# The prologue of a four-layer kernel: input requested behind a small slice of the constants, first norm taken late, bias table made inside the first FFN

## The chip, the cores and the metric

One core of one Trainium2 chip. The metric is device time in microseconds (us) of one execution, as the median of the runs. A profiled execution gives the span, from the first instruction to the last, and its own device time, which is a little longer than the span.

## The reference

The input is `x`, 512 tokens by 1024 features in float32. Two hybrid layers come first, then an even and an odd layer of another kind. A hybrid layer is

```python
x = x + 0.5 * swiglu(rmsnorm(x, ffn1_norm), ffn1_gate, ffn1_up, ffn1_down)
z = rmsnorm(x, mix_norm) @ w_in          # split into the inputs of four mixers
y = concat(y_a, y_b, y_c, y_d) @ w_out
x = x + y
x = x + 0.5 * swiglu(rmsnorm(x, ffn2_norm), ffn2_gate, ffn2_up, ffn2_down)
```

with `swiglu(x, g, u, d) = (silu(x @ g) * (x @ u)) @ d`, hidden width 2816, and `rmsnorm(x, g) = x * rsqrt(mean(x*x) + eps) * g`. Mixer A adds to its logits a learned bias `rel_bias[t5_bucket(distance)]`, a table of 32 buckets by 4 heads; it is first needed far behind the first FFN.

## The kernel before

Everything is kept transposed: `x[:, k, :]` is chunk k (128 features) by 512 tokens, eight chunks. Products are split for precision: a weight unit (128 partitions x 1024 floats, 512 KB) is rounded into `w_hi` by ScalarE (ACT, `split_unit`, L1511) and its rest `w_lo` is formed by VectorE (DVE, `split_rest`, L1984). The activations are split in the same way into `xn_hi` (ACT) and `xn_lo` (DVE, `late_chunk`, L1973). Each product of a chunk then takes three matmuls of 512 columns (L856, L857, L858), so a unit is 24 matmuls. Weight units come through a ring of four slots: the DMA for a unit is issued by SP once the unit four before it was used (`unit_ps`).

Each engine has a program of its own, in a fixed order, and semaphores tie them together. `pe_ffn` runs units 0 and 1 together, chunk by chunk, so that it can begin with the first split chunk, then unit 2, then the mean of squares (`pe_mean`, L851, eight matmuls) for FFNs other than the first, then unit 3, and then the loop over the other gate and up units. With a late norm the products are made from x times the gain, and the factor `1/rms` (`gain_r`) is multiplied in when the results are taken out of PSUM: DVE takes the gate (L1997), ACT applies Silu (L1520), GpSimd (POOL) multiplies by the factor (L2694), DVE takes the up product (L2001) and only then forms `w_lo` of unit 4, for which PE's loop waits. So in every FFN but the first, the factor comes out of ACT (Ln at L1493, Exp at L1495, then a table load for Silu at L1503) while PE works on unit 3.

The prologue: SP requests all constants (`cst`, and the tail `PRO_W` of them, with `flip` and `onehot`, into arena tiles 12 and 13), `rel_bias`, the four blocks of x, the small parameter rows, and the first four weight units. ACT requests the other parameter rows; between those of layer 0 and layer 1 it copies the bias values made by two small matmuls (PE L1398) and writes them to DRAM (L1907); later it reads them back with overlapping strides, 1 MB in all (L1910). PE transposes x (L1405), takes the mean (L851), transposes the rows (L1414), and flips the four bias tiles (L1419), all before the first FFN matmul. DVE copies x out of PSUM (L2626). ACT squares x (L1463), copies the columns (L1916), splits units 0 and 1, computes the factor, makes `xn_hi` (L1498) and copies the bias tiles (L1501).

Of the kernel before, what the change touches and what calls it, by code (L numbers as in the profile page):

```python
# [16 lines left out]
P = 128  # L17
SEQ = 512
# [114 lines left out]
CONST_W = _at  # L133
PRO_W = BIAS_N + P


# [180 lines left out]
def program(nc, I, out):  # L317
    ctx = ExitStack()
    with ctx:
# [66 lines left out]
        ident = C("ident")  # L386
        ROW_BANKS = [5, 6, 7, 3]
        SQ, RT = 22, 30
# [399 lines left out]
        def _(e):  # L788
            sp = Eng(e)
            e.dma_start(cst[:, :], I["consts"][:, 0:CONST_W - PRO_W]).then_inc(consts_in.h, 16)  # L790
            e.dma_start(arena[:, 12:14, :].rearrange("p t c -> p (t c)")[:, 0:PRO_W],
                        I["consts"][:, CONST_W - PRO_W:]).then_inc(relb_in.h, 16)
            e.dma_start(relb[0:32, :], I["rel_bias"]).then_inc(relb_in.h, 16)
            for tb in range(TB):
# [9 lines left out]
            for i, n in enumerate(("s5_a_re_2", "s5_a_im_2")):  # L804
                for q in range(2):
                    e.dma_start(rows[i * SSM_G:(i + 1) * SSM_G, 3, q * SSM_P:(q + 1) * SSM_P], I[n][0]).then_inc(rows_in.h, 16)
            e.dma_start(ldt[64:96, :], I["s5_log_dt_2"][0].unsqueeze(1)).then_inc(ldt_in.h, 16)
            for l in range(DEPTH):
                sp.l = l
                sp_ffn(sp, STAGES["ffn1", l], I["ffn1_gate"][l], I["ffn1_up"][l], I["ffn1_down"][l])  # L810
                e.dma_start(gup[:, :], I["b_gate_up"][l]).then_inc(gup_in.h, 16)
                sp_z(sp, STAGES["in", l], I["w_in"][l].rearrange("(k p) n -> p k n", p=P), l)
                sp_out(sp, STAGES["out", l], None, I["w_out"][l], Y_HYB)
                sp_ffn(sp, STAGES["ffn2", l], I["ffn2_gate"][l], I["ffn2_up"][l],
                       I["ffn2_down"][l])
# [55 lines left out]
        def pe_ffn(pe, st, n, order=tuple(range(KD))):  # L871
# [8 lines left out]
            if n < 3 * DEPTH:  # L880
                pe.e.wait_ge(x_ready.h, n * KD + (2 if n else KD))
            for j, k in enumerate(order):
                pe.e.wait_ge(xn_lo_ready.h, st.splits * KD + j + 1)
                for m in range(2):
                    mm = split_product(pb[2 * m][:, :], st.slot(m), k, xn_hi[:, k, :], xn_lo[:, k, :], j == 0, j == KD - 1)
                    if j == KD - 1:
                        mm.then_inc(unit_ps.h, 1)
            pe.e.wait_ge(x_ready.h, n * KD + KD)
            up_unit(1, 2)
            if n:  # L890
                pe_mean(pe, turn(n))
            up_unit(3, 3)
            with pe.e.Fori(0, NF // 2 - 1) as i:
                for c in range(2):
                    pair = f * NF + 2 * i + c
                    for g, (bank, taken, start) in enumerate(((c, g_scaled, 0), (2 + c, h_full, h_full.start))):
                        m = 4 + 2 * c + g
                        pe.e.wait_ge(u_lo.h, u0 + SLOTS * i + (m + 1))
                        pe.e.wait_ge(taken.h, pair + (start + 1))
                        for k in range(KD):  # L900
                            mm = split_product(pb[bank][:, :], st.slot(m), k, xn_hi[:, k, :], xn_lo[:, k, :], k == 0, k == KD - 1)
                        mm.then_inc(unit_ps.h, 1)
# [487 lines left out]
        def _(e):  # L1390
            pe = Eng(e)

            pe.e.wait_ge(consts_in.h, 16)
            pe.e.wait_ge(relb_in.h, 32)
            pe.e.wait_ge(relb_neg.h, 1)
            half = BIAS_N // 2
            for q in range(2):
                nc.tensor.matmul(pb[6 + q][0:A_HEADS, 0:half], relb[0:33, :], C("onehot")[0:33, q * half:(q + 1) * half],  # L1398
                                 start=True, stop=True).then_inc(pro_ps.h, 1)
            pe.e.wait_ge(token_dma.h, 16 * TB)  # L1400
            for k in range(KD):
# [5 lines left out]
                mm.then_inc(pro_ps.h, 1)  # L1407
            pe.e.wait_ge(pro_sb.h, 2)
            pe_mean(pe, turn(0))
            pe.e.wait_ge(rows_in.h, 16 * N_ROW_DMAS)  # L1410
            pe.e.wait_ge(ldt_row.h, 1)
            pe.e.wait_ge(x_ready.h, KD)
            for i in range(4):
                nc.tensor.transpose(pb[ROW_BANKS[i]][:, 0:P], rows[:, i, :], ident).then_inc(pro_ps.h, 1)  # L1414
            pe.e.wait_ge(pro_sb.h, 2 + 4)
            pe.e.wait_ge(bias_dma.h, 32)
            pe.e.wait_ge(norm_ln.h, turn(0) + 1)
            for h in range(A_HEADS):
                nc.tensor.matmul(pb[4 + h][:, :], C("flip"), arena[:, 8 + h, :], start=True, stop=True).then_inc(pro_ps.h, 1)  # L1419
            for l in range(DEPTH):  # L1420
# [58 lines left out]
        def act_late_norm(act, n, st, g, order=tuple(range(KD))):  # L1479

            if n == 0:
                act_units(act, st, 0, 2)
            else:
                for j, k in enumerate(order):
                    act.e.wait_ge(x_ready.h, n * KD + k + 1)
                    if k < j:
                        act.e.wait_ge(unit_ps.h, st.units)
                    nc.scalar.activation(xn_hi[:, k, :], x[:, k, :], ACT.Identity, scale=g(k)).then_inc(xn_hi_ready.h, 1)
                    nc.scalar.activation(T(SQ + j), x[:, k, :], ACT.Square).then_inc(sq_done.h, 1)
                act_units(act, st, 2, 4)  # L1490
            nc.scalar.preload_act_table_set(LN_EXP)
            act.e.wait_ge(norm_ps.h, turn(n) + 1)
            nc.scalar.activation(gain_r, pb[MEAN_BANK][:, :], ACT.Ln, bias=C("eps")).then_inc(norm_ln.h, 1)  # L1493
            act.e.wait_ge(norm_ln.h, turn(n) + 1)
            nc.scalar.activation(gain_r, gain_r, ACT.Exp, scale=-0.5).then_inc(norm_r.h, 1)  # L1495
            if n == 0:
                for k in range(KD):
                    nc.scalar.activation(xn_hi[:, k, :], x[:, k, :], ACT.Identity, scale=g(k)).then_inc(xn_hi_ready.h, 1)  # L1498
                for h in range(A_HEADS):
                    act.e.wait_ge(pro_ps.h, KD + 4 + 2 + h + 1)  # L1500
                    nc.scalar.activation(bias[:, h, :], pb[4 + h][:, :], ACT.Copy).then_inc(pro_sb.h, 1)  # L1501
                act_units(act, st, 2, 4)
            nc.scalar.preload_act_table(ACT.Silu if st.is_ffn else ACT.Gelu_apprx_tanh)  # L1503
# [378 lines left out]
        def _(e):  # L1882
# [6 lines left out]
            for l in range(DEPTH):  # L1889
                for n, c in LAYER_ROWS:  # L1890
# [7 lines left out]
                    else:  # L1898
                        e.dma_start(rows[r:r + c, 1, :], I[n][l].rearrange("(k p) -> k p", p=P)).then_inc(rows_in.h, 16)
                if l == 0:  # L1900
                    half = BIAS_N // 2
                    bv4 = arena[0:A_HEADS, 20:22, 0:half]
                    for q in range(2):
                        act.e.wait_ge(pro_ps.h, q + 1)
                        nc.scalar.activation(bv4[:, q, :], pb[6 + q][0:A_HEADS, 0:half], ACT.Copy).then_inc(pro_sb.h, 1)
                    act.e.wait_ge(pro_sb.h, 2)
                    e.dma_start(bias_dram.ap().rearrange("h (q n) -> h q n", q=2), bv4).then_inc(bias_dma.h, 16)  # L1907
            act.e.wait_ge(bias_dma.h, 16)

            e.dma_start(arena[:, 8:8 + A_HEADS, :], bass.AP(bias_dram, 0, [[1, P], [BIAS_N, A_HEADS], [1, SEQ]])  # L1910
                        ).then_inc(bias_dma.h, 16)
            act_squares(act, 0)
            act.e.wait_ge(pro_ps.h, 2 + KD + 4)
            for i, (dst, n) in enumerate(((col1, NR1), (col2, NR2), (col3, NR3), (s5col, 3 * SSM_G))):
# [705 lines left out]
        def _(e):  # L2620
# [3 lines left out]
            for k in range(KD):  # L2624
                dve.e.wait_ge(pro_ps.h, 2 + k + 1)
                nc.vector.tensor_copy(x[:, k, :], pb[k % 4][:, :]).then_inc(x_ready.h, 1)  # L2626
            dve.e.wait_ge(rows_zero.h, 1)
            dve.e.wait_ge(ldt_in.h, 16)
            nc.vector.tensor_copy(rows[64:64 + SSM_G, 3, :], ldt[64:96, :].to_broadcast([SSM_G, P])).then_inc(ldt_row.h, 1)
            dve.e.wait_ge(consts_in.h, 16)  # L2630
            dve.e.wait_ge(pro_sb.h, 2 + 4)
            for l in range(DEPTH):
# [11 lines left out]
                if l == 0:  # L2644
                    dve_units(dve, ffn1, 0, 2)
                    for k in range(KD):
                        late_chunk(dve, ffn1, gain("ffn1_norm"), k, k)
                dve_ffn(dve, ffn1, l * 3, z)
                dve_take(dve, ffn1, add_half)
# [37 lines left out]
        def pool_ffn(pool, st, n):  # L2687

            pool_pairs(pool, turn(n), (st.splits + 1) * KD if n else None)
            pool.e.wait_ge(norm_r.h, turn(n) + 1)  # L2690
# [84 lines left out]
        def _(e):  # L2775
            pool = Eng(e)
            nc.gpsimd.memset(rows[:, :, :], 0.0).then_inc(rows_zero.h, 1)
            pool.e.wait_ge(consts_in.h, 16)
            for l in range(DEPTH):
# [47 lines left out]
```

## Time and profile before

| | |
|---|---|
| median of 3 runs | 3483.84 us (3483.67 to 3484.84) |
| profiled execution, its own time | 3482.52 us |
| profiled execution, span | 3480.7 us |
| PE busy | 3359.6 us, 97% of the span |
| first FFN matmul starts | 37.41 us |
| 96 matmuls of 512 columns of the first four units, from there | about 22.3 us |

Times in a timeline are from the start of the span. A row of it is start, duration, engine, line, operation, out<-in, count, and in brackets how long the engine sat idle before it and what ended that; an engine with a q (SPq, ACTq, PEq) is its sequencer, which issues DMAs.

### The profile page before, as it was taken

To read this page: it belongs to the slowest core of one execution; us is meant where nothing else is said; L and a number is where in the kernel's file an instruction comes from. 1 tells how busy PE (TensorE), PEld (TensorE's weight loads), DVE (VectorE), ACT (ScalarE), POOL (GpSimd) and SP (SyncE) were. 2 spreads that over 40 slices of the span, in tenths; PEclk is the share of its full clock that TensorE was granted. 3 is DMA by queue.
4 is the path that set the end of the run, shared out by engine and by line. 5 is a ranking of instruction groups with operands and counts; after the bars stand their busy time and mean duration, and the time that the engine had idled before them with its cause. 6 is when DMAs were issued, how large, how long until landed. Compare 5 with 4: busy or idle time off the path is not lost.

```text
span 3480.7 us, 39701 instructions
## 1 busy us (share of the span) xinstructions
PE 3359.6 (97%) x14384; PEld 2578.8 (74%) x14384; DVE 1595.7 (46%) x2295; ACT 1170.0 (34%) x1726; POOL 411.5 (12%) x285
## 2 busy tenths in 40 slices
PE   7999999999999999999899999999999999899998
PEld 5888775778887788876677888565678886668886
DVE  3332489643323433288834331944343327643322
ACT  4332345432323332245533321214333214543322
POOL 1110002111100110000211100400111003111100
PEclk9999999999999999999999999999999999999999
DMA  4333231033333333332023333440223332223332
GB/s 138 93 94 97 85 79 50 3 89 96 91 96 91 90 96 92 95 79 75 1 64 88 96 92 95 99 76 31 65 86 96 93 94 85 61 79 90 96 94 76
DMA packets 420124, 286.04 MB, mean 82 GB/s; under 512 B 57416, under 2 KB 395180, under 8 KB 419884
## 3 DMA queue, kind: packets, MB, share of 16 engines
q1 hardware_dynamic: 419200, 283.62, 28.5%
q8 instruction: 61, 1.00, 0.1%
q10 hardware_dynamic: 828, 1.13, 0.1%
q14 instruction: 35, 0.29, 0.0%
HBM read 280.24 MB, written 4.47 MB: 82 GB/s over the span
## 4 chain that ended last, share of the span: by engine, by line
PE 90%; DVE 6%; ACT 2%; issue 2%; POOL 0%; DMA 0%; DVEq 0%; ACTq 0%; SPq 0%; POOLq 0%
PE bank L856 26%; PE bank L857 26%; PE bank L858 25%; PE bank L851 1%; PE bank L1147 1%; PE bank L1146 1%; PE bank L1165 1%; PE bank L1261 1%; PE bank L1267 1%; PE bank L1384 1%; DVE small L2257 1%; PE bank L996 0%; PE bank L998 0%; PE bank L997 0%; PE bank L1348 0%
## 5 line engine op out<-in xcount | busy, mean ns | idle before, releaser
L858 PE MATMUL bank<-xn_lo,w_hi 128*128 128x512 f32 x2800 | 1097.5, 392 | 0.0
L856 PE MATMUL bank<-xn_hi,w_hi 128*128 128x512 f32 x2496 | 1000.2, 401 | 42.8 <-DVE xn_lo L1973 20.1
L1984 DVE TENSOR_TENSOR w_lo<-wring,w_hi 128x1024 fp32r<-128x1024 f32 x478 | 594.5, 1245 | 926.0 <-ACT w_hi L1511 925.1
L857 PE MATMUL bank<-xn_hi,w_lo 128*128 128x512 f32 x2496 | 989.3, 396 | 0.0
L1511 ACT ACTIVATE w_hi<-wring 128x1024 fp32r<-128x1024 f32 x490 | 517.6, 1059 | 1194.7 <-DMA wring<-in_ffn_down 358.5
L858 PEld LDWEIGHTS bank<-xn_lo,w_hi 128*128 128x128 f32 x2800 | 528.7, 189 | 132.5
L856 PEld LDWEIGHTS bank<-xn_hi,w_hi 128*128 128x128 f32 x2496 | 470.0, 188 | 165.0 <-issue 49.4
L857 PEld LDWEIGHTS bank<-xn_hi,w_lo 128*128 128x128 f32 x2496 | 470.8, 189 | 104.6 <-issue 2.6
L857 PE MATMUL bank<-h_hi,w_lo 128*128 (+1 forms) x1056 | 420.4, 398 | 0.0
L856 PE MATMUL bank<-h_hi,w_hi 128*128 (+1 forms) x1056 | 415.8, 394 | 0.0
L858 PE MATMUL bank<-h_lo,w_hi 128*128 (+1 forms) x1056 | 415.2, 393 | 0.0
L2001 DVE TENSOR_TENSOR arena<-bank,arena 128x512 f32 x132 | 91.3, 692 | 564.7 <-PE bank L858 538.2
L2694 POOL TENSOR_TENSOR arena<-arena,scratch 128x512 f32<-128x512 f32 x132 | 170.0, 1288 | 1255.1 <-ACT arena L1520 1255.1
L856 PEld LDWEIGHTS bank<-h_hi,w_hi 128*128 128x128 f32 x1056 | 198.2, 188 | 50.8
L858 PEld LDWEIGHTS bank<-h_lo,w_hi 128*128 128x128 f32 x1056 | 198.2, 188 | 47.2
L857 PEld LDWEIGHTS bank<-h_hi,w_lo 128*128 128x128 f32 x1056 | 198.2, 188 | 46.6
L2685 POOL TENSOR_TENSOR arena<-arena 128x512 f32<-128x512 f32 x49 | 74.2, 1531 | 1146.3 <-ACT arena L1823 443.4
L1520 ACT ACTIVATE arena<-scratch 128x512 f32<-128x512 f32 x132 | 83.4, 632 | 244.7 <-DVE scratch L1997 244.7
L1524 ACT ACTIVATE h_hi<-arena x132 | 83.6, 633 | 213.7 <-DVE arena L2001 213.7
L856 PE MATMUL bank<-z_hi,w_hi 128*128 128x512 f32 (+1 forms) x304 | 124.2, 408 | 8.3 <-DVE xn_lo L1979 7.4
L857 PE MATMUL bank<-z_hi,w_lo 128*128 128x512 f32 (+1 forms) x304 | 121.7, 400 | 0.0
L1997 DVE TENSOR_TENSOR scratch<-bank,scratch 128x512 f32<-128x512 f32 x132 | 90.3, 684 | 58.1 <-ACT scratch L1495 53.0
(382 smaller groups left out, 2913.7 us busy)
## 6 DMA issues: line engine op xcount, KB each, us to landing
wring<-in_ffn_gate SPq DMA_DIRECT2D x88, 512.0 KB, 3.8
wring<-in_ffn_up SPq DMA_DIRECT2D x88, 512.0 KB, 3.8
wring<-in_ffn_down SPq DMA_DIRECT2D x88, 512.0 KB, 3.5
wring<-in_ffn_w_gate SPq DMA_DIRECT2D x44, 512.0 KB, 3.8
wring<-in_ffn_w_up SPq DMA_DIRECT2D x44, 512.0 KB, 3.8
wring<-in_ffn_w_down SPq DMA_DIRECT2D x44, 512.0 KB, 3.5
wring<-in_w_in SPq DMA_DIRECT2D x34, 512.0 KB, 3.7
wring<-in_w_out SPq DMA_DIRECT2D x16, 512.0 KB, 3.6
```

The lines of the kernel that those rows point to most:

```text
L851: mm = nc.tensor.matmul(pb[MEAN_BANK][:, :], C("mean1024"), T(SQ + 2 * j), start=(j == 0), stop=(j == 3))
L856: nc.tensor.matmul(ps, w_hi[:, slot, t, 0:M], hi, start=start, stop=False)
L857: nc.tensor.matmul(ps, w_lo[:, slot, t, 0:M], hi, start=False, stop=False)
L858: return nc.tensor.matmul(ps, w_hi[:, slot, t, 0:M], lo, start=False, stop=stop)
L1511: nc.scalar.activation(w_hi[:, slot, :, :].rearrange("p k c -> p (k c)"), wunit[:, slot, :], ACT.Copy).then_inc(u_hi.h, 1)
L1520: nc.scalar.activation(sg[:, c, :], gate[c], ACT.Silu).then_inc(sg_ready.h, 1)
L1524: nc.scalar.activation(h_hi[:, bass.ds(2 * i + c, 1), :].rearrange("p a c -> p (a c)"), arena[:, bass.ds(2 * i + (H_LO + c), 1), :].rearra ...
L1984: nc.vector.tensor_tensor(w_lo[:, slot, :, :].rearrange("p k c -> p (k c)"), wunit[:, slot, :], w_hi[:, slot, :, :].rearrange("p k c -> p ...
L1997: nc.vector.tensor_tensor(gate[c], pb[c][:, :], gain_r, ALU.mult).then_inc(g_scaled.h, 1)
L2001: nc.vector.tensor_tensor(h, pb[2 + c][:, :], sg[:, c, :], ALU.mult).then_inc(h_full.h, 1)
L2685: nc.gpsimd.tensor_tensor(T(SQ + 2 * j), T(SQ + 2 * j), T(SQ + 2 * j + 1), ALU.add).then_inc(sq_pool.h, 1)
L2694: nc.gpsimd.tensor_tensor(sg[:, c, :], sg[:, c, :], gain_r, ALU.mult).then_inc(sg_scaled.h, 1)
```

## The change

SP requests a first slice of the constants (`FIRST_W`, 384 columns, 192 KB, with `ident` and `mean1024`), then x at once, then the rows, and only then the rest of the constants, the tail and `rel_bias`. PE transposes x, then the rows, then makes the bias values with the two small matmuls; the mean moves behind unit 2 of the first FFN as in the other FFNs, and the four flips stand behind unit 3. ACT issues all its row requests without a stop, splits units 0 and 1, copies the columns, and then per chunk makes `xn_hi` and the square; behind these it copies the bias values and writes them to DRAM, splits units 2 and 3, computes the factor, reads the bias back (1 MB), and copies the four flipped tiles before it loads the table for Silu. POOL waits for all of `xn_lo` before it adds squares. Row banks move to 5, 7, 3, 1.

```diff
@@ SP
-            e.dma_start(cst[:, :], I["consts"][:, 0:CONST_W - PRO_W]).then_inc(consts_in.h, 16)
-            e.dma_start(arena[:, 12:14, :].rearrange("p t c -> p (t c)")[:, 0:PRO_W],
-                        I["consts"][:, CONST_W - PRO_W:]).then_inc(relb_in.h, 16)
-            e.dma_start(relb[0:32, :], I["rel_bias"]).then_inc(relb_in.h, 16)
+            e.dma_start(cst[:, 0:FIRST_W], I["consts"][:, 0:FIRST_W]).then_inc(consts_in.h, 16)
             for tb in range(TB): ...            # x, then the rows, then ldt
+            e.dma_start(cst[:, FIRST_W:], I["consts"][:, FIRST_W:CONST_W - PRO_W]).then_inc(relb_in.h, 16)
+            e.dma_start(arena[:, 12:14, :].rearrange("p t c -> p (t c)")[:, 0:PRO_W],
+                        I["consts"][:, CONST_W - PRO_W:]).then_inc(relb_in.h, 16)
+            e.dma_start(relb[0:32, :], I["rel_bias"]).then_inc(relb_in.h, 16)
@@ pe_ffn
+            if n == 0:
+                pe.e.wait_ge(pro_sb.h, 4)
...
             up_unit(1, 2)
-            if n:
-                pe_mean(pe, turn(n))
+            if n == 0:
+                pe.e.wait_ge(pro_sb.h, 4 + 2)
+            pe_mean(pe, turn(n))
             up_unit(3, 3)
+            if n == 0:
+                pe.e.wait_ge(bias_dma.h, 32)
+                pe.e.wait_ge(norm_ln.h, turn(0) + 1)
+                for h in range(A_HEADS):
+                    nc.tensor.matmul(pb[4 + h][:, :], C("flip"), arena[:, 8 + h, :], start=True, stop=True).then_inc(pro_ps.h, 1)
@@ act_late_norm
-                act_units(act, st, 0, 2)
-            else:
...
+            if n == 0:
+                act.e.wait_ge(pro_sb.h, 4)
+            for j, k in enumerate(order):
+                ... xn_hi of chunk k, square of chunk k
+            if n == 0:
+                ... two copies of the bias values, their write to DRAM
+                act.e.wait_ge(relb_in.h, 48)
+            act_units(act, st, 2, 4)
             nc.scalar.preload_act_table_set(LN_EXP)
             act.e.wait_ge(norm_ps.h, turn(n) + 1)
             ... Ln, Exp
             if n == 0:
-                for k in range(KD):
-                    nc.scalar.activation(xn_hi[:, k, :], x[:, k, :], ACT.Identity, scale=g(k)).then_inc(xn_hi_ready.h, 1)
+                act.e.wait_ge(bias_dma.h, 16)
+                act.e.dma_start(arena[:, 8:8 + A_HEADS, :], bass.AP(bias_dram, 0, [[1, P], [BIAS_N, A_HEADS], [1, SEQ]])
+                                ).then_inc(bias_dma.h, 16)
                 for h in range(A_HEADS):
                     act.e.wait_ge(pro_ps.h, KD + 4 + 2 + h + 1)
                     nc.scalar.activation(bias[:, h, :], pb[4 + h][:, :], ACT.Copy).then_inc(pro_sb.h, 1)
-                act_units(act, st, 2, 4)
             nc.scalar.preload_act_table(ACT.Silu if st.is_ffn else ACT.Gelu_apprx_tanh)
@@ ACT, ahead of the first FFN
-            act_squares(act, 0)
-            act.e.wait_ge(pro_ps.h, 2 + KD + 4)
+            act_units(act, STAGES["ffn1", 0], 0, 2)
+            act.e.wait_ge(pro_ps.h, KD + 4)
             for i, (dst, n) in enumerate(((col1, NR1), (col2, NR2), (col3, NR3), (s5col, 3 * SSM_G))): ...
@@ PE, ahead of the first FFN
-            (two bias matmuls ahead of x; pe_mean and the four flips ahead of the FFN)
+            (two bias matmuls behind the row transposes, waiting for relb_in 48)
@@ pool_ffn
-            pool_pairs(pool, turn(n), (st.splits + 1) * KD if n else None)
+            pool_pairs(pool, turn(n), (st.splits + 1) * KD)
```

## Rows read from the trace of the kernel before

**Rows 1.** The page: span, and the chain by engine.

```profile
span 3480.7 us, 39701 instructions
...
PE 90%; DVE 6%; ACT 2%; issue 2%; POOL 0%; DMA 0%; DVEq 0%; ACTq 0%; SPq 0%; POOLq 0%
```

**Rows 2.** Stretches: length, busy by engine, PE's granted clock, DMA share, GB/s.

```profile
26.00:27.00 1.00, 0.91 (x3) 0.35 (x3) 0.00 (x0) 0.00 (x0) 0.35 (x1) 1.00 0.02 8
...
33.00:34.00 1.00, 1.00 (x2) 0.48 (x2) 0.10 (x1) 1.00 (x3) 0.00 (x0) 0.50 0.00 0
...
50.00:60.00 10.00, 10.00 (x45) 8.08 (x44) 4.26 (x5) 4.33 (x5) 2.59 (x2) 1.00 0.55 154
```

**Rows 3.** Timeline of SP, 0 to 45 us: DMA issues.

```profile
1.20 0.42 SPq L791 DMA_DIRECT2D arena<-in_consts  x1
...
2.13 2.32 SPq L795 DMA_DIRECT2D arena<-in_x  x4
...
9.33 0.50 SPq L807 DMA_DIRECT2D ldt<-in_s_log_dt  x1
...
10.34 4.27 SPq L655 DMA_DIRECT2D wring<-in_ffn_up  x1
```

**Rows 4.** DMA issues, whole span: count, KB each, median us to landing.

```profile
wring<-in_ev_w_in SPq DMA_DIRECT2D x8, 1024.0 KB, 5.8
...
arena<-in_consts SPq DMA_DIRECT2D x1, 384.0 KB, 8.1
```

**Rows 5.** Line 655, issues of 9.87 and 10.34 us: time to landing.

```profile
DMA to landing us min/median/max: 8.3/9.0/9.8
```

**Rows 6.** Timeline of ACT, 0 to 45 us.

```profile
13.59 0.74 ACTq L1895 DMA_DIRECT2D rows<-in_a_q_norm  x2
...
17.46 0.27 ACTq L1897 DMA_DIRECT2D rows<-in_d_k_norm  x1
...
28.01 0.57 ACT L1916 ACTIVATE col<-bank 128x112 f32<-128x112 f32 x3 [3.62 <-PE bank L1414]
...
28.58 2.02 ACT L1511 ACTIVATE w_hi<-wring 128x1024 fp32r<-128x1024 f32 x2
...
38.06 2.02 ACT L1501 ACTIVATE bias<-bank 128x512 f32<-128x512 f32 x4
```

**Rows 7.** The chain that ended last, in order of time: longest pieces.

```profile
12.79 5.58 DMA bias_by_distance<-arena
...
1123.42 3.45 PE bank L851 x8
```

**Rows 8.** Timeline of PE, 0 to 45 us.

```profile
15.07 5.52 PE L1405 MATMUL bank<-cst,arena 128*128 128x128 f32 x32 [2.78 <-DMA arena<-in_x]
...
32.74 5.23 PE L1419 MATMUL bank<-arena 128*128 128x512 f32 x8 [4.77 <-ACT scratch L1493]
37.41 0.80 PE L856 MATMUL bank<-xn_hi,w_hi 128*128 128x512 f32 x1
```

**Rows 9.** Timeline of DVE, 0 to 45 us.

```profile
28.82 0.18 DVE L2634 COPY cur<-col 128x13 f32<-128x13 f32 x1 [6.06 <-ACT s5col L1916]
...
29.69 2.36 DVE L1984 TENSOR_TENSOR w_lo<-wring,w_hi 128x1024 fp32r<-128x1024 f32 x2 [0.44 <-ACT w_hi L1511]
33.90 5.39 DVE L1973 SCALAR_TENSOR_TENSOR xn_lo<-x,col,xn_hi 128x512 fp32r<-128x512 f32 x8 [1.86 <-ACT xn_hi L1498]
```

**Rows 10.** Timeline of ACT in layer 1's first FFN, 1108 to 1142 us.

```profile
1108.25 0.71 ACT L1488 ACTIVATE xn_hi<-x,col 128x512 fp32r<-128x512 f32 x1
...
1109.38 0.71 ACT L1488 ACTIVATE xn_hi<-x,col 128x512 fp32r<-128x512 f32 x1
...
1126.89 0.69 ACT L1493 ACTIVATE scratch<-bank,cst 128x512 f32<-128x512 f32 x1 [11.94 <-PE bank L851]
...
1128.26 1.28 ACT L1503 ACT_TABLE_LOAD   x1
```

**Rows 11.** Timeline of PE in layer 1's first FFN: the loop's first matmul.

```profile
1133.77 0.50 PE L856 MATMUL bank<-xn_hi,w_hi 128*128 128x512 f32 x1 [1.35 <-DVE w_lo L1984]
```

More of the change, by code:

```diff
@@ L134 @@
 PRO_W = BIAS_N + P
+FIRST_W = sum(CONST_COLS["mean1024"])
+assert max(CONST_COLS[_n][0] for _n in ("ident", "mean1024")) < FIRST_W
 ROWS1 = [("ffn1_norm", 2 * KD), ("mix_norm", 2 * KD), ("ffn2_norm", 2 * KD),
@@ L386, in program @@
         ident = C("ident")
-        ROW_BANKS = [5, 6, 7, 3]
+        ROW_BANKS = [5, 7, 3, 1]
         SQ, RT = 22, 30
@@ L1393, in _ @@
             pe.e.wait_ge(consts_in.h, 16)
[L1394 to L1399, printed above, removed]
             pe.e.wait_ge(token_dma.h, 16 * TB)
@@ L1407, in _ @@
                 mm.then_inc(pro_ps.h, 1)
-            pe.e.wait_ge(pro_sb.h, 2)
-            pe_mean(pe, turn(0))
             pe.e.wait_ge(rows_in.h, 16 * N_ROW_DMAS)
@@ L1414, in _ @@
                 nc.tensor.transpose(pb[ROW_BANKS[i]][:, 0:P], rows[:, i, :], ident).then_inc(pro_ps.h, 1)
[L1415 to L1419, printed above, removed]
+            pe.e.wait_ge(relb_in.h, 48)
+            pe.e.wait_ge(relb_neg.h, 1)
+            half = BIAS_N // 2
+            for q in range(2):
+                nc.tensor.matmul(pb[4 + 2 * q][0:A_HEADS, 0:half], relb[0:33, :], C("onehot")[0:33, q * half:(q + 1) * half],
+                                 start=True, stop=True).then_inc(pro_ps.h, 1)
             for l in range(DEPTH):
@@ L1481, in act_late_norm @@
             if n == 0:
-                act_units(act, st, 0, 2)
-            else:
[L1484 to L1487, printed above, removed]
-                    nc.scalar.activation(xn_hi[:, k, :], x[:, k, :], ACT.Identity, scale=g(k)).then_inc(xn_hi_ready.h, 1)
-                    nc.scalar.activation(T(SQ + j), x[:, k, :], ACT.Square).then_inc(sq_done.h, 1)
-                act_units(act, st, 2, 4)
+                act.e.wait_ge(pro_sb.h, 4)
+            for j, k in enumerate(order):
+                act.e.wait_ge(x_ready.h, n * KD + k + 1)
+                if k < j:
+                    act.e.wait_ge(unit_ps.h, st.units)
+                nc.scalar.activation(xn_hi[:, k, :], x[:, k, :], ACT.Identity, scale=g(k)).then_inc(xn_hi_ready.h, 1)
+                nc.scalar.activation(T(SQ + j), x[:, k, :], ACT.Square).then_inc(sq_done.h, 1)
+            if n == 0:
+                half = BIAS_N // 2
+                bv4 = arena[0:A_HEADS, 20:22, 0:half]
+                for q in range(2):
+                    act.e.wait_ge(pro_ps.h, KD + 4 + q + 1)
+                    nc.scalar.activation(bv4[:, q, :], pb[4 + 2 * q][0:A_HEADS, 0:half], ACT.Copy).then_inc(pro_sb.h, 1)
+                act.e.wait_ge(pro_sb.h, 4 + 2)
+                act.e.dma_start(bias_dram.ap().rearrange("h (q n) -> h q n", q=2), bv4).then_inc(bias_dma.h, 16)
+                act.e.wait_ge(relb_in.h, 48)
+            act_units(act, st, 2, 4)
             nc.scalar.preload_act_table_set(LN_EXP)
@@ L1496, in act_late_norm @@
             if n == 0:
-                for k in range(KD):
-                    nc.scalar.activation(xn_hi[:, k, :], x[:, k, :], ACT.Identity, scale=g(k)).then_inc(xn_hi_ready.h, 1)
+                act.e.wait_ge(bias_dma.h, 16)
+                act.e.dma_start(arena[:, 8:8 + A_HEADS, :], bass.AP(bias_dram, 0, [[1, P], [BIAS_N, A_HEADS], [1, SEQ]])
+                                ).then_inc(bias_dma.h, 16)
                 for h in range(A_HEADS):
@@ L1501, in act_late_norm @@
                     nc.scalar.activation(bias[:, h, :], pb[4 + h][:, :], ACT.Copy).then_inc(pro_sb.h, 1)
-                act_units(act, st, 2, 4)
             nc.scalar.preload_act_table(ACT.Silu if st.is_ffn else ACT.Gelu_apprx_tanh)
@@ L1899, in _ @@
                         e.dma_start(rows[r:r + c, 1, :], I[n][l].rearrange("(k p) -> k p", p=P)).then_inc(rows_in.h, 16)
[L1900 to L1911, printed above, removed]
-            act_squares(act, 0)
-            act.e.wait_ge(pro_ps.h, 2 + KD + 4)
+            act_units(act, STAGES["ffn1", 0], 0, 2)
+            act.e.wait_ge(pro_ps.h, KD + 4)
             for i, (dst, n) in enumerate(((col1, NR1), (col2, NR2), (col3, NR3), (s5col, 3 * SSM_G))):
@@ L2624, in _ @@
             for k in range(KD):
-                dve.e.wait_ge(pro_ps.h, 2 + k + 1)
+                dve.e.wait_ge(pro_ps.h, k + 1)
                 nc.vector.tensor_copy(x[:, k, :], pb[k % 4][:, :]).then_inc(x_ready.h, 1)
@@ L2629, in _ @@
             nc.vector.tensor_copy(rows[64:64 + SSM_G, 3, :], ldt[64:96, :].to_broadcast([SSM_G, P])).then_inc(ldt_row.h, 1)
-            dve.e.wait_ge(consts_in.h, 16)
-            dve.e.wait_ge(pro_sb.h, 2 + 4)
+            dve.e.wait_ge(pro_sb.h, 4)
             for l in range(DEPTH):
@@ L2647, in _ @@
                         late_chunk(dve, ffn1, gain("ffn1_norm"), k, k)
+                    dve.e.wait_ge(relb_in.h, 48)
                 dve_ffn(dve, ffn1, l * 3, z)
@@ L2777, in _ @@
             nc.gpsimd.memset(rows[:, :, :], 0.0).then_inc(rows_zero.h, 1)
-            pool.e.wait_ge(consts_in.h, 16)
+            pool.e.wait_ge(relb_in.h, 48)
             for l in range(DEPTH):
```

## The prediction

> **What bounds the kernel now.** I read the page first. PE carries 90% of the chain over a span of 3480.7 us [rows 1]. Next the stretches: from 40 us on PE is busy without a gap, 10.00 of 10 us at 50 to 60 [rows 2]. So whatever the change does, it does ahead of the first FFN's loop, and a shift of the first matmul of that loop (unit 4) moves the end by the same amount: PE has no idle time later in that FFN that could absorb it. The first FFN matmul is at 37.41 [rows 8], and 96 matmuls for units 0 to 3 follow without a wait. In the stretch 50 to 60 us the 10 us hold some 43 matmuls, 0.232 us from start to start (the 45 records include both ends). So a unit is 24 x 0.232 = 5.56, and the loop's unit 4 starts at 37.41 + 22.25 = 59.7. This is the time to beat.
>
> Then the timelines of SP, ACT, PE and DVE up to 45 us, for who waits for whom. The x transposes start at 15.07, when x has landed [rows 8]. The second weight unit (w1), issued at 10.34, lands 9.8 later, at 20.1 [rows 3, 5]. The DMA engines are busy without a break up to about 26 us [rows 2], so in that time what counts is how many bytes stand ahead of a transfer. Last, layer 1's first FFN around 1108 to 1135 us: it already has the order (late norm, mean behind unit 2) that the first FFN is to get [rows 10, 11].
>
> **Front part: when the first FFN matmul starts after the change.**
>
> *x.* Ahead of and with x there are now 192 + 2048 = 2240 KB. Before, the constants with their tail, 1844 + 384 KB, had the same place and landed at 1.20 + 8.1 = 9.3 [rows 3, 4]. So x lands at 9.3 instead of 15.0. The work from there to the last DVE copy of this part (x and the ldt row) took from 15.07 to 28.82 - 6.06 = 22.76, which is 7.7 [rows 8, 9]; it now ends at 17.1. The ldt row needs its own DMA, now issued a little earlier and behind x, so it is in time.
>
> *Rows.* ACT issues layer 1's rows from 13.59 to 17.73 now, 4.14 long [rows 6]. Without the stop for the bias values they start near 9.6 (the stop is what lies between) and end at 13.8. A small DMA of ACT's queue under load took 5.58 (the bias write) [rows 7], so the rows are in at 19.4; at the least some 2 us sooner, if the DRAM write is the dearer kind. The row transposes then end at 20.1. Neither end of this matters for what follows, as w1 is later.
>
> *Weights.* Ahead of w1 in the DMA engines stand the same bytes as before, only in another order: constants, x, rows, rel_bias, w0. I put it where it was, at 20.1. The early end is 19.6 (the 1 MB read of the bias, issued at 18.4, no longer competes); the late end is a rival below. In the new ACT order `split_unit` of units 0 and 1 stands ahead of the column copies. It waits for w1: split to 21.2 (2.02 for two [rows 6]), then the column copies, about 0.75 (28.01 to 28.72 before) -> 22.0. DVE waits for the columns: 0.5 for the small copies, 2.36 for two `w_lo`, 0.7 for the first chunk [rows 9] -> 25.6. **The FFN starts at 25.6, 11.8 earlier than before.** The early x is worth nothing here beyond getting out of the way: the start hangs on w1.
>
> PE's two bias matmuls stand between row transposes and FFN; 2.3 long before, they end by 22.5, ahead of 25.6, so they cost nothing. Would that cover go, they would cost 2.3.
>
> **Back part: from the first FFN matmul to unit 4.** Chunks arrive from ACT every 1.13 us (1108.25 to 1109.38, both an `xn_hi` and a square) [rows 10], and PE takes 6 x 0.232 = 1.39 per chunk, so PE isn't starved. Units 0 and 1 take 11.1. The clock: PE idled from 28.0 to 32.74, and then the granted clock was 0.50 in 33 to 34 [rows 2], the lower of 1.2 and 2.4 GHz; the flips took 5.23 instead of the 3.45 that eight such matmuls take at full clock (the mean of layer 1) [rows 7, 8], 1.8 more. After the change PE has only about 2.5 us of work between 15 and 25.6, so I charge the same 1.7; ends 0 and 2. Units 0 and 1 end at 25.6 + 11.1 + 1.7 = 38.4, unit 2 at 44.0. ACT's work for units 2 and 3 (eight chunks to 31.2, two small copies, the write, two splits) ends near 35, DVE and POOL by 39: hidden under unit 2.
>
> The mean, 3.45 [rows 7], moves from ahead of the FFN to here: 47.4. Unit 3 ends at 53.0. Meanwhile ACT does Ln and Exp (1126.89 to 1128.26 is 1.37 [rows 10]) -> 48.8 and only then requests the 1 MB read of the bias. The nearest row is the 1024 KB unit of the even layer, 5.8 to landing [rows 4] -> 54.6, a wait of 1.6 behind unit 3. The bounds: no wait at all (landing within 4.2), and 7.6, as this very transfer was issued at 18.4 and DMA traffic had ended by 26 [rows 2, 7], then under load: a wait of 3.4. I take 5.8 because the engines are nearly idle at 49. The flips at full clock take 3.45 -> 58.1.
>
> Now the new wait. ACT can't go on to Silu before it has copied the fourth flipped tile (0.5 to 0.6; four took 2.02 [rows 6], each follows its flip) -> 58.7, and loaded the table, 1.28 [rows 10] -> 60.0. From the end of the table load (1129.54) to PE's first loop matmul (1133.77) layer 1 shows 4.2: Silu, POOL's product, DVE's product, `w_lo` of unit 4 [rows 10, 11]. Here everything else is ready, so **unit 4 starts at 64.2**. In layer 1 this chain is hidden by unit 3 but for 1.35 [rows 11]; here the flips and ACT's copies push it out from under unit 3, and PE idles for the whole 6.1 behind the flips.
>
> The sum: -11.8 (start) + 1.7 (clock) + 3.45 (mean) + 1.6 (wait for the read) + 3.45 (flips) + 6.1 (ACT, POOL, DVE behind the flips) = +4.5 (64.2 - 59.7). Against the profiled execution: 3482.5 + 4.5 = 3487.0; the median is 1.3 above that execution, so 3488.3 us, 0.13% more than 3483.84. About 0.2% (7 us) is what a measurement of this kernel can tell from no change, so this is "same", on the slow side.
>
> Two rules of the Trainium skill bear on the back part; the sum does without them. The page "ScalarE: Activation LUTs", section "What ACT_TABLE_LOAD costs", puts a switch of table sets at about 2.66 us, as a drain of about 1.38 comes with the load. In layer 1 the Ln-to-Silu switch shows only the 1.28 from Exp's end to Silu's start [rows 10]; by the rule the chain behind the flips would be 1.4 longer and the sum +5.9, by the row it is +4.5. The page "DMA: Bandwidth & Descriptors", section "Anatomy of one DMA", gives about 2.0 us plus bytes over 436 GB/s for a DMA issued by GpSimd; an estimate from it for 1 MB is 4.4 us, which would leave a wait of 0.2 and a sum of +3.1, where the row has 5.8.
>
> **Rivals.**
>
> *Cover holds (chance 0.20).* The read lands under unit 3 and the first FFN matmuls run at full clock. For it: the DMA engines are nearly idle then, and the clock row shows 1.00 up to 32 us despite gaps. Against: the 5.8 row. Price: +4.5 - 1.6 - 1.7 = +1.2, 3485.0.
>
> *Slower by over 0.2% (0.15): w1 comes late.* Issuing w1 took SP 4.27 us [rows 3], up to 14.6, about when x had landed, and w1 landed 5.5 after that. After the change the constants' 1.7 MB stand between rows and weights; if the issue now stays blocked until these and rel_bias have landed (near 17.3: 9.3 for x, 2 for the rows, 6 for some 2 MB at the pace of x), w1 lands at 22.8, 2.7 later. Price: +7.2, 3491.0. It decides from w1 at 22.6 on. For it: that stall is in the trace. Against: the large pieces of the constants are few per byte, and the stall may count pieces, not bytes.
>
> *The weights come early (0.10).* If w1 lands by 18, the rows (columns at 20.8) set the start: 24.4, 1.2 earlier: +3.3, 3487.1. Against: the bytes ahead of it are the same.
>
> *Faster by over 0.2% (0.03).* Even with start 22.2 (x alone sets it), full clock and a hidden read the sum is -2.2; it needs the chain behind the flips gone too, that is, something of the order read wrongly by me.
>
> **How the numbers follow.** My forecast, 3488.3, has 0.52, its own range 3486.5 to 3490.5. The range reaches from the cover's case with some more, 3483.5, to past the late weights, 3492.5. Same: 0.52 + 0.20 + 0.10 = 0.82; slower 0.15, faster 0.03.
>
> **What would show it.** In the changed profile: x transposes at about 9.4; ACT's first split of w1 near 20.1 and the column copies behind it; first FFN matmul at 25.6; first FFN matmuls 0.46 apart for some 3 us; mean at 44.0; flips at 54.6, behind a wait for the DMA of the bias; ACT's Silu right behind a table load at 58.7; unit 4 at 64.2 after an idle time of about 6 us put down to DVE's w_lo. A first matmul at 23 or 28 would prove the front part wrong, unit 4 soon after the flips the back part.

## The result, and the profile after

The changed kernel takes 3489.89 us (median of 20 runs, 3488.72 to 3494.96) against 3484.90 us before in the same series (3482.22 to 3487.19): ratio 1.0015, 95% interval 1.0009 to 1.0022, or +5.0 us. In a second series the same two kernels gave 3490.16 and 3483.81, ratio 1.0018 (1.0009 to 1.0027). So the kernel became slower, by a little less than the 0.2% that I had set as the bound, though both intervals reach past it. The forecast was 3488.3, +4.5.

The page of the changed kernel: span, and the chain by engine. It answers to [rows 1].

```profile
span 3487.0 us, 39705 instructions
...
PE 91%; DVE 4%; issue 2%; ACT 2%; POOL 1%; DMA 0%; SPq 0%; DVEq 0%; ACTq 0%; POOLq 0%
```

SP's timeline of the changed kernel, and from the view of line 657 for the issue at 10.13 its time to landing; they answer to [rows 3, 5].

```profile
1.19 1.85 SPq L794 DMA_DIRECT2D arena<-in_x  x4
...
8.14 0.42 SPq L807 DMA_DIRECT2D cst<-in_consts  x1
...
10.13 4.84 SPq L657 DMA_DIRECT2D wring<-in_ffn_up  x1
```

```profile
DMA to landing us min/median/max: 12.1/12.1/12.1
```

The second weight unit (w1) lands at 22.2 instead of 20.1. The rate of the DMA engines bears on it. In the stretch 5 to 15 us, in the kernel before and then in the changed one, they moved 373 GB/s with a busy share of 1.03, and now 318 with 0.93.

```profile
5.00:15.00 10.00, 2.29 (x4) 0.37 (x4) 0.00 (x0) 2.13 (x3) 0.00 (x0) 1.00 1.03 373
```

```profile
5.00:15.00 10.00, 4.21 (x20) 4.24 (x21) 2.60 (x4) 1.08 (x1) 0.00 (x0) 1.00 0.93 318
```

These ten microseconds hold different transfers in the two kernels, so they overstate the difference: from 15 to 20 us it is the kernel before that is slower, 267 against 310 GB/s. Over all of 0 to 20 us the mean is 306 GB/s before and 284 now. By 20 us that is some 0.4 MB less, and at these rates 1.4 to 1.6 us (an estimate from the two means), most of the 2.1 by which w1 is later.

ACT's timeline of the changed kernel [rows 6, 10]: the split of w1 and the column copies right behind it, then Exp and the read of the bias, which is requested as Exp starts and not when it has ended, the last bias copy, the table load and Silu.

```profile
22.20 1.06 ACT L1523 ACTIVATE w_hi<-wring 128x1024 fp32r<-128x1024 f32 x1 [0.54 <-DMA wring<-in_ffn_up]
23.16 0.54 ACT L1916 ACTIVATE col<-bank 128x112 f32<-128x112 f32 x3
...
50.93 0.63 ACT L1507 ACTIVATE scratch<-scratch 128x512 f32<-128x512 f32 x1
50.94 0.41 ACTq L1510 DMA_DIRECT2D arena<-bias_by_distance  x1
...
59.95 0.60 ACT L1514 ACTIVATE bias<-bank 128x512 f32<-128x512 f32 x1 [0.26 <-PE bank L903]
60.57 1.28 ACT L1515 ACT_TABLE_LOAD   x1
61.86 0.63 ACT L1532 ACTIVATE arena<-scratch 128x512 f32<-128x512 f32 x1
```

PE's timeline [rows 8, 11]: x transposes, row transposes, first FFN matmul, mean, flips, and unit 4.

```profile
10.79 6.01 PE L1410 MATMUL bank<-cst,arena 128*128 128x128 f32 x32 [10.79 <-DMA arena<-in_x]
20.03 1.11 PE L1417 MATMUL bank<-cst,rows 128*128 128x128 f32 x4 [3.23 <-DMA rows<-in_d_k_norm]
...
27.38 0.76 PE L859 MATMUL bank<-xn_hi,w_hi 128*128 128x512 f32 x1 [4.01 <-DVE xn_lo L1973]
...
46.57 3.59 PE L854 MATMUL bank<-arena,cst 128*128 128x512 f32 x8
...
56.22 3.70 PE L903 MATMUL bank<-arena 128*128 128x512 f32 x8 [0.48 <-DMA arena<-bias_by_distance]
...
66.07 0.79 PE L859 MATMUL bank<-xn_hi,w_hi 128*128 128x512 f32 x1 [6.15 <-DVE w_lo L1984]
```

The granted clock [rows 2], third from the right, is half (1.2 of 2.4 GHz) as the FFN begins, and again as its loop begins. Both times it had fallen before, while PE was idle: it was 1.00 up to 18 us, with PE idle since 16.8, and 0.50 from 19 on; and 1.00 up to 63 us, with PE idle since 59.9, and 0.50 from 64 on.

```profile
19.00:20.00 1.00, 0.00 (x0) 0.00 (x0) 0.00 (x0) 0.00 (x0) 0.00 (x0) 0.50 0.92 250
...
31.00:32.00 1.00, 1.00 (x4) 0.81 (x3) 0.62 (x2) 1.00 (x3) 0.00 (x0) 0.50 0.00 0
...
63.00:64.00 1.00, 0.00 (x0) 0.00 (x0) 0.00 (x0) 0.44 (x1) 0.83 (x1) 0.68 0.00 0
...
68.00:69.00 1.00, 1.00 (x4) 0.81 (x3) 0.47 (x1) 0.50 (x1) 0.00 (x0) 0.50 0.00 0
```

And the first mean behind the first FFN, from the chain in order of time. Before it is at 406.40 (and 407.69 in a second profile); I use it below as the mark of what the first FFN and all ahead of it take.

```profile
414.34 3.45 PE bank L854 x8
```

**Where the time went.** First the point to compare with. The prediction worked out 59.7 for unit 4 in the kernel before. Its trace has the 97th matmul of the FFN, which is the first of unit 4, at 60.10:

```profile
60.10 0.40 PE L856 MATMUL bank<-xn_hi,w_hi 128*128 128x512 f32 x1
```

The first three matmuls take 1.10 there (37.41 to 38.51) instead of 0.70, so the first 72 take 17.1 and not the 16.7 of 72 x 0.232.

Unit 4 now starts at 66.07, 6.0 later: start of the FFN -10.0, half clock +2.1 (72 matmuls from 27.38 to 46.57 take 19.2 instead of 17.1), mean +3.45, wait for the read +0.6, flips +3.45, behind the flips +6.4. From unit 4 to the mark it takes 348.3 instead of 346.3: the loop starts at half clock, 2.0 more. At the mark the profiled execution is 7.9 behind; at its end it is 6.3 behind, since from the mark to the last mean it took 1.4 less.

### The profile page after: what moved, and what is told of

Same layout as the page of the kernel before. It is cut to its first block, busy times and chain, and to the rows that moved or that the text cites. A ratio compares the mean times of both kernels' runs of the same rounds, so it can differ in the third digit from the quotient of the medians.

```text
span 3487.0 us, 39705 instructions
## 1 busy us (share of the span) xinstructions
PE 3361.4 (96%) x14384; PEld 2578.3 (74%) x14384; DVE 1597.8 (46%) x2295; ACT 1168.4 (34%) x1725; POOL 412.9 (12%) x285
## 4 chain that ended last, share of the span: by engine, by line
PE 91%; DVE 4%; issue 2%; ACT 2%; POOL 1%; DMA 0%; SPq 0%; DVEq 0%; ACTq 0%; POOLq 0%
PE bank L859 26%; PE bank L860 25%; PE bank L861 25%; PE bank L1278 2%; PE bank L854 1%; PE bank L1158 1%; PE bank L1157 1%; PE bank L1176 1%; PE bank L1272 1%; PE bank L1395 1%; DVE small L2257 1%; DVE arena L2303 0%; PE bank L1007 0%; PE bank L1009 0%; PE bank L1008 0%
```

## The experiments

All were timed beside the kernel before. "Mark" is the start of the mean behind the first FFN. Times are only comparable within a series: the kernel before had a median of 3483.81 beside c_after, e_flips_early, e_x_late and e_weights_first, 3486.20 beside c_before, e_warm_front, e_warm_gap and e_best, and 3485.35 beside e_warm_front2, c_best and e_best_warm. Ratios are to the kernel before of the same series; they are the recorded ones, and differ from the quotient of the two medians by up to 0.0005.

| run | first FFN matmul | unit 4 | mark | median us | ratio, 95% interval |
|---|---|---|---|---|---|
| c_before | 38.68 | 61.38 | 407.69 | 3484.99 | 0.9998 (0.9989 to 1.0007) |
| c_after | 27.91 | 65.71 | 413.48 | 3490.16 | 1.0018 (1.0009 to 1.0027) |
| e_flips_early | 27.84 | 60.43 | 406.83 | 3484.23 | 0.9999 (0.9990 to 1.0008) |
| e_x_late | 27.89 | 66.00 | 413.71 | 3490.10 | 1.0019 (1.0010 to 1.0028) |
| e_weights_first | 25.20 | 63.81 | 412.01 | 3489.66 | 1.0017 (1.0008 to 1.0026) |
| e_warm_front | 28.06 | 66.07 | 413.94 | 3489.84 | 1.0014 (1.0005 to 1.0023) |
| e_warm_front2 | 27.13 | 63.44 | 411.67 | 3487.43 | 1.0010 (1.0001 to 1.0019) |
| e_warm_gap | 27.55 | 65.66 | 412.05 | 3489.39 | 1.0012 (1.0003 to 1.0021) |
| e_best | 21.68 | 55.16 | 401.57 | 3477.90 | 0.9977 (0.9968 to 0.9986) |
| c_best | 22.36 | 54.69 | 401.08 | 3477.84 | 0.9979 (0.9970 to 0.9988) |
| e_best_warm | 21.33 | 53.92 | 400.33 | 3476.68 | 0.9980 (0.9971 to 0.9989) |

### The two kernels once more

> The changed kernel once more, unedited, as the control of this batch. Expected: ratio to the kernel before 1.001 to 1.002; first FFN matmul at 27.4, the loop's unit 4 at 66.1, the second mean (end of the first FFN) near 414.3, where the kernel before has 406.4. If the +7.9 at that mean is the change's and the 1.4 given back later is scatter of the attention stages, this profile shows again +7.9 there and another pattern behind it.

> The kernel before once more, unedited, for a second profile. Expected: ratio 1.000; second mean at 406.4 within 0.5 as in the first profile; if the stages behind the first FFN scatter by themselves, its later means lie off the first profile's by a piece of 1.4 or more.

The mark of the changed kernel is 413.48 here, that of the kernel before 407.69; with the first profiles that is 413.5 to 414.3 against 406.4 to 407.7. So the change costs 5.8 to 7.9 at the mark, about 7. I had expected c_before within 0.5 of 406.4, and that missed by 0.8. The flips alone account for its later mark: they took 6.56 where [rows 8] have 5.23. The granted clock was still 0.50 at 37 to 38 us there, where the first profile has 1.00 from 36 on.

```profile
32.68 6.56 PE L1419 MATMUL bank<-arena 128*128 128x512 f32 x8 [4.77 <-ACT scratch L1493]
```

From the mark to the last mean the four profiles take 3052.2 and 3053.5 (before) and 3050.9 and 3052.2 (after): executions scatter there by a us or two whatever the kernel, and the 1.4 "given back" is of that size.

The clock term scatters too. In c_after the 72 matmuls from 27.91 to 46.20 take 18.3, 1.2 more than in the kernel before, where the first profile of the changed kernel has 2.1 more. The wait for the read (0.6) and the 6.4 behind the flips are the same in both.

### The flips ahead of the mean

```diff
             up_unit(1, 2)
             if n == 0:
                 pe.e.wait_ge(pro_sb.h, 4 + 2)
+                pe.e.wait_ge(bias_dma.h, 32)
+                (the four flips)
+                pe.e.wait_ge(pro_sb.h, 4 + 2 + 1)
             pe_mean(pe, turn(n))
             up_unit(3, 3)
-            if n == 0: (the four flips)
@@ ACT
             nc.scalar.preload_act_table_set(LN_EXP)
+            (read of the bias, four copies: ahead of Ln and Exp)
```

> The 1 MB read of the bias, the four flips and ACT's four copies moved from behind unit 3 to ahead of the mean (behind unit 2). Same work. Theory (the idle 6.1 us stands there because ACT's copies and the table load come between flips and Silu, and the half clock behind it follows from the idle time): flips at 46.2, mean at 49.7, unit 3 at 53.1 to 58.7, unit 4 at 60.0 after a wait of 1.4 as in layer 1, at full clock: second mean near 406.3, 8 us sooner than in the changed kernel, about the time of the kernel before. Rival (the idle time is the price of the late norm itself in the first FFN, whatever the flips do): unit 4 stays at 65 to 66.

PE's timeline: flips, mean, and unit 4.

```profile
46.47 3.59 PE L899 MATMUL bank<-arena 128*128 128x512 f32 x8
49.90 3.60 PE L854 MATMUL bank<-arena,cst 128*128 128x512 f32 x8
...
60.43 0.49 PE L859 MATMUL bank<-xn_hi,w_hi 128*128 128x512 f32 x1 [1.35 <-DVE w_lo L1983]
```

The same work in another order: the wait ahead of unit 4 falls from 6.15 to the 1.35 of layer 1, the mark from 413.48 to 406.83, and the time from 3490.16 to 3484.23, equal to the kernel before (3483.81). The theory holds to about 0.5 us. The whole net loss of the change sits in where the flips stand, with the read ahead of them and the copies behind them. From unit 4 to the mark it takes 346.4, as in the kernel before (346.3), so the half clock at the loop's start is gone as well.

One thing does not show in the table. The profiled execution of this run is its slowest, 3488.08: from the mark to the next mean it took 348.8, where the four profiles of the two kernels take 342.2 to 344.8. PE's waits there are the same as in c_after, but the granted clock was 0.95 over 600 to 760 us, against 0.97 and 0.98 in the others. So the scatter behind the mark is at least in part the clock's.

### x late again

```diff
-            for tb in range(TB): (x)
             sp.e.wait_ge(rows_zero.h, 1)
...
+            (rest of the constants, tail, rel_bias, then x, then the rows)
```

> The changed kernel with x requested behind the constants, their tail and rel_bias again, as before the change (only the 192 KB slice ahead of them). Theory (the first FFN starts when the second weight unit has landed and was split; the bytes ahead of it are the same in either order): x lands near 15, the x copies end near 22.3, the column copies near 23.8, first FFN matmul at 27.4 within 0.7, time as the changed kernel within 1 us. Rival (the early x is what brings the FFN forward): first FFN matmul 4 to 5 us later, 32, and the kernel that much slower.

PE's and ACT's timelines:

```profile
15.16 6.59 PE L1410 MATMUL bank<-cst,arena 128*128 128x128 f32 x32 [15.16 <-DMA arena<-in_x]
...
27.89 0.76 PE L859 MATMUL bank<-xn_hi,w_hi 128*128 128x512 f32 x1 [2.99 <-DVE xn_lo L1973]
```

```profile
20.90 1.06 ACT L1523 ACTIVATE w_hi<-wring 128x1024 fp32r<-128x1024 f32 x1 [0.42 <-DMA wring<-in_ffn_up]
23.65 0.57 ACT L1916 ACTIVATE col<-bank 128x112 f32<-128x112 f32 x3 [1.70 <-PE bank L1417]
```

x lands 4.4 later and the FFN starts at 27.89, where c_after has 27.91. The early request of x is worth nothing in this kernel. The reason is not quite the one given: here w1 is split at 20.9, earlier than in c_after (22.73), and the columns wait 1.70 for the row transposes. So with x early w1 sets the start, with x late the transposes do, and the two happen to lie together. The rates of the DMA engines are close to the kernel before again: 381 GB/s over 5 to 15 us, 303 over 0 to 20 us.

### Weights ahead of the constants

```diff
             (x, rows, ldt)
-            (rest of the constants, tail, rel_bias)
@@ sp_ffn, first FFN, behind its second weight unit
+            (rest of the constants, tail, rel_bias)
```

> The changed kernel with the first two weight units requested right behind the rows, and the rest of the constants, their tail and rel_bias behind these. Theory (the second weight unit sets the start): it lands near 17, 5 sooner; then the rows (in at 20.0) set the start, columns copied by 22, first FFN matmul at 25.4 to 26 (the bias matmuls, waiting for rel_bias, may hold PE to 25.8): 1.5 to 2 us faster than the changed kernel. Rival (something else in the prologue sets the start): first FFN matmul stays at 27.4.

w1 lands at 16.6, the FFN starts at 25.20, the mark is 1.5 earlier: as the theory said. PE's two bias matmuls now wait for rel_bias and end at 25.13, just ahead of the FFN; DVE's first chunk is ready at about the same time:

```profile
22.84 2.29 PE L1424 MATMUL bank<-arena,relb 33*4 33x320 f32 x4 [1.92 <-DMA relb<-in_rel_bias]
```

In the time, 3489.66 against 3490.16, the 1.5 can't be told from scatter.

### PE kept busy

```diff
             (x transposes)
+            (e_warm_front: 2, e_warm_front2: 4 float32 matmuls of 512 columns, result unused)
             (row transposes, bias matmuls)
+            (e_warm_front: 2, e_warm_front2: 5)
@@ e_warm_gap: behind the flips
+                pe.e.wait_ge(pro_sb.h, 4 + 2 + 1)
+                (6 matmuls into bank 4)
```

> The changed kernel with four extra float32 matmuls of 512 columns on PE (results unused), two ahead of the row transposes and two behind the bias matmuls, into a bank that the first FFN overwrites. Theory (the first 12 matmuls of the first FFN run at the lower clock because PE idled from 17 to 20 and from 23 to 27 us): the granted clock is up again when the FFN starts at 27.4 to 28, the matmuls stand 0.23 apart from the first on, units 0 and 1 end at 38.5 to 39 instead of 40.6: 1.5 to 2.3 us faster than the changed kernel. Rival (the clock comes up only some time into the FFN whatever ran before): no gain, or 0.5 lost where the extra matmuls delay the FFN.

> The changed kernel with nine extra float32 matmuls of 512 columns (results unused), four between the x transposes and the row transposes, five behind the bias matmuls, so that PE is busy from the x transposes to within half a us or so of the first FFN matmul. The earlier version had four and left PE idle for 3.7 us ahead of the FFN, and the clock fell as the FFN began. Theory (that idle time is what lowers the clock): with it filled, the granted clock is 1.00 from the first FFN matmul on, units 0 and 1 take 11.1 us instead of 13.2, second mean near 411.9: 2 us faster than the changed kernel. Rival: the clock falls at the start of the FFN all the same.

> The changed kernel with six extra float32 matmuls of 512 columns (results unused) behind the flips, in the bank of the first flip once ACT has copied it, so that PE works through 5.2 of the 6.1 us that it idles ahead of unit 4. Theory (the idle time lowers the clock, and the loop's first matmuls pay for it): unit 4 still starts at 66.0, its matmuls are 0.23 apart, and the second mean is 1.4 to 2 us sooner, at 412.3. Rival (no cost behind the gap): second mean unchanged at 413.5 to 414.3.

The stretch 28 to 30 us in e_warm_front, then in e_warm_front2:

```profile
28.00:30.00 2.00, 1.94 (x5) 1.63 (x6) 2.00 (x4) 2.00 (x5) 0.00 (x0) 0.59 0.00 0
```

```profile
28.00:30.00 2.00, 2.00 (x11) 1.61 (x10) 1.68 (x3) 2.00 (x5) 0.00 (x0) 1.00 0.00 0
```

The first of these missed: PE still idled 3.66 ahead of the FFN, and the clock fell as the FFN began. With the idle time down to 0.29 it stayed at 1.00, and the mark came 1.8 sooner than in c_after. Of this 0.8 is an earlier start (w1 landed at 21.95 there, in c_after at 22.73), which the extra matmuls did not bring; the 72 matmuls to the mean take 16.8 instead of 18.3, and that is theirs. Behind the flips, in e_warm_gap, the six extra calls show with two records each:

```profile
59.33 5.31 PE L906 MATMUL bank<-x,cst 128*128 128x512 f32 x12
65.66 0.49 PE L859 MATMUL bank<-xn_hi,w_hi 128*128 128x512 f32 x1 [1.01 <-DVE w_lo L1987]
```

From unit 4 to the mark it takes 346.4 here, 347.8 and 348.3 in the two profiles of the changed kernel, 346.3 in both profiles of the kernel before. So the idle time behind the flips costs 1.4 to 1.9 more than its own length. The ratios of e_warm_front2 and e_warm_gap, 1.0010 and 1.0012, lie below the 1.0018 of c_after, but their intervals overlap with its: the gains are shown at the mark and not in the time.

### A version that beats both

```diff
             (x, rows, ldt)
-            (rest of the constants, tail, rel_bias)
+            (tail, rel_bias)                      # tail_in
@@ sp_ffn, first FFN, behind its second weight unit
+            (rest of the constants)               # relb_in
@@ PE, bias matmuls
-            pe.e.wait_ge(relb_in.h, 48)
+            pe.e.wait_ge(tail_in.h, 32)
@@ DVE
+            dve_units(dve, STAGES["ffn1", 0], 0, 2)
             dve.e.wait_ge(pro_sb.h, 4)
@@ and the flips ahead of the mean, as above
```

> A version meant to beat both: the changed kernel with the flips ahead of the mean, the constants' tail and rel_bias right behind the rows, then the first two weight units, then the rest of the constants; DVE forms w_lo of units 0 and 1 before it waits for the columns. Theory: w1 lands near 18, the rows near 20 set the start, columns copied at 21.6, first FFN matmul at 23 to 23.5; unit 4 about 4.5 sooner than with the flips alone moved, at 56: second mean near 402.5, against 406.4 before: 3.5 to 4 us faster than the kernel before. Rival (something else takes over: the bias's write and read now end too late for the flips): flips wait, and the kernel is no faster than the one with the flips alone moved.

> The best version once more, unedited, as the control for the next one: ratio to the kernel before 0.997 to 0.9985, second mean at 401.6 within 1.

> The best version with twelve extra float32 matmuls (results unused): eight of 384 columns as soon as the first slice of constants is there (PE idles till x has landed), three between the x and the row transposes, one behind the bias matmuls. Theory: PE is at full clock from about 8 us on, the x transposes run faster, the first FFN matmul stays at 21.7 (rows set it) and runs at full clock: second mean near 399.4, 2 us faster than the best version. Rival (the extra matmuls delay what is behind them, or the clock falls anyhow): no gain or up to 1 us lost.

PE's timeline of e_best:

```profile
18.59 0.66 PE L1418 MATMUL bank<-cst,rows 128*128 128x128 f32 x4 [2.40 <-DMA rows<-in_d_k_norm]
...
21.68 0.76 PE L861 MATMUL bank<-xn_hi,w_hi 128*128 128x512 f32 x1 [1.27 <-DVE xn_lo L1974]
...
55.16 0.50 PE L861 MATMUL bank<-xn_hi,w_hi 128*128 128x512 f32 x1 [1.35 <-DVE w_lo L1985]
```

The row transposes start at 18.6 and 18.9, some 1.1 to 1.4 us sooner than I had assumed for the rows, and the FFN starts at 21.7 and 22.4 instead of 23 to 23.5. The times are 0.9977 and 0.9979 of the time before, some 7 to 8 us faster where I had expected 3.5 to 4, and by the ratios some 12 to 14 us faster than the changed kernel. The mark is 4.8 to 6.6 sooner than in the two profiles of the kernel before; the rest of the 7 to 8 is of the size of the later scatter, and no run explains it. The extra matmuls of e_best_warm keep the clock up, but unit 2 then waits for its `w_lo`; 0.7 to 1.2 is left at the mark where 2 was expected, and in the ratio (0.9980) no gain can be told.

```profile
34.29 0.47 PE L861 MATMUL bank<-xn_hi,w_hi 128*128 128x512 f32 x1 [1.58 <-DVE w_lo L1991]
```

## Why the prediction was right, and where its steps missed

The forecast +4.5 met +5.0 and +6.3 in two series. The shape of the loss was the forecast one, a long idle time behind the flips with the mean and the flips now inside the FFN, and the run that moves the flips bears it out. That the size came so close is in part luck: several terms missed, and together they were 3.5 too low at the mark of the first profile.

- *Unit 4 at 59.7 in the kernel before.* It is at 60.10. All sums of the prediction compare with a point 0.4 too early.
- *x lands at 9.3.* It was used from 10.79. No effect, as the text said and e_x_late showed.
- *w1 stays at 20.1, as the same bytes stand ahead of it.* Failed: 22.2, and 22.7 in c_after. The bytes are the same, but they moved at 284 instead of 306 GB/s over the first 20 us. In e_x_late, with the large pieces first, w1 was split at 20.90; in the six profiles with x first and the weights last it was split at 21.95 to 22.88. So the order costs w1 1.1 to 2.0; which of the transfers is the slow one was not tried. The FFN's start was thus -10.0 instead of -11.8. The rival of the late w1 had the place right; by its own sign, w1 at 22.6, the first profile falls short and c_after (22.73) just passes. Its cause did not show: it had the issue of w1 blocked until 17.3, and the issue ended at 15.0 (10.13 + 4.84).
- *Clock at the FFN's start, +1.7.* The mechanism held. Beside 72 x 0.232 the term was 2.5 in the first profile and 1.6 in c_after. It depends on where the lower clock's end falls: c_before shows the same for its flips.
- *Mean +3.45, flips +3.45.* As read from layer 1.
- *Wait for the 1 MB read, +1.6.* 0.6, for two reasons of about the same size. The read was requested at 50.94, as Exp started, 0.9 behind the mean and not 1.4. And it was used at 56.22, that is 5.3 with its issue instead of 5.8; the estimate of 4.4 that the prediction gives beside the row was 0.9 too short.
- *Behind the flips, +6.1.* 6.4 from the flips' 3.45 on, 6.15 of it idle. The strongest step, and e_flips_early confirms it: with the read, the flips and the copies ahead of the mean the loss goes.
- *Left out: the clock behind that idle time*, 1.4 to 2.0 (e_warm_gap and both kernels' profiles). I had charged the lower clock where PE idles 4.8 in [rows 8] and not asked the same of the 6.1 that I had just predicted.

In the first profile start and clock were 2.6 too low, the read 1.0 too high, the time behind the flips 0.3 too low, the missed clock 2.0, and the point to compare with 0.4 too early: 4.5 + 2.6 - 1.0 + 0.3 + 2.0 - 0.4 = 8.0, against 7.9 at the mark. That the medians show less, 5.0 and 6.3, agrees with the two pairs of marks (5.8 to 7.9) and the later scatter; the forecast was closer than its terms.

Of the table load the trace agrees with the row and not with the larger price of the Trainium skill's page "ScalarE: Activation LUTs" (section "What ACT_TABLE_LOAD costs", about 2.66 us with its drain): the copy ends at 60.55, the load takes 60.57 to 61.85, Silu starts at 61.86.

## What to carry to other kernels

Work that is moved into the shadow of something else has a tail of its own: follow not only the moved instructions but what the other engines still owe after them (here four copies and a table load ahead of Silu), and put it ahead of the chain that the next stage needs. Look for the transfer that lands last before asking for an earlier first one. And where a prediction has TensorE idle for as long as here (4.8 and 6.1 us), charge the matmuls behind it with the lower clock too.

## What the runs showed of the hardware

In the changed kernel the granted clock fell while PE was idle: it was 0.50 from 19 us on, with the last matmul ended at 16.8 and the next at 20.03, and in the 6.15 us behind the flips it went from 1.00 at 62 to 63 to 0.50 from 64 on, where it stayed to 70. It doesn't fall at the same distance in each execution: in e_warm_front, with 3.7 us idle ahead of the first FFN, it fell only about when the matmuls came back. With that time filled to within 0.3 us it stayed at 1.00.

Twelve full-size matmuls of useless work (six calls) behind the flips did not delay unit 4, at 65.66 against 65.71 in c_after, and gave 1.4 to 1.9 us back by the mark.

And the order of transfers changed their total rate: over the first 20 us 306 GB/s in the kernel before, 303 in e_x_late, and 284 with x ahead of the large pieces of the constants.
